# Decoder step on eight cores: where in a block the sample group's state transfers are issued, and the place of the last sums of squares

### What is the reference?

```python
def layer(x, mem_k, mem_v, conv_prev, pool_prev, pos, ...):      # twice, for prompt and for sample
    h = rmsnorm(x, norm_g)
    hc, bc, cc, gc, hp, gp, q, ga, mc, mp, ma = jnp.split(h @ w_in, idx, axis=-1)
    u_ext = concatenate([conv_prev, cc * hc], axis=1)            # conv_prev: the last 2 rows
    y_conv = sum(conv_w[k] * u_ext[:, k:k + t] for k in range(3))
    conv_br = (bc * y_conv * silu(gc)) @ w_br_conv
    p_ext = concatenate([pool_prev, hp], axis=1)                 # pool_prev: the last 15 rows
    mixed = causal_multiscale_pool(p_ext, pos)                   # windows 2, 4, 8, 16, less hp
    pooled = einsum('btgc,gcd->btgd', mixed, pool_w) * pool_scale
    pool_br = (pooled * silu(gp)) @ w_br_pool
    att_br = (softmax(q @ mem_k.T / 16) @ mem_v * silu(ga)) @ w_br_att
    merged = sigmoid(mc) * conv_br + sigmoid(mp) * pool_br + sigmoid(ma) * att_br
    return x + merged @ w_out, u_ext[:, -2:], p_ext[:, -15:]     # x, new conv state, new pool state
# x_prompt (8, 2048, 1024), x_sample (128, 4, 1024), 2 layers; at the end y = rmsnorm(x, final_norm_g)
```

### Which lines change?

The steps `stc` and `str` of `st_p` move, in blocks 2 and 3, from behind the attention steps to the head of the block. In the plan they now stand in front of the steps of `late`, which hold the stores of y and the reload of x in block 2. In block 3's output projection the sum of squares of the previous tile comes after chunk 3 instead of chunk 2, and the final multiplications of the previous tile come after chunks 4 and 7 instead of 3 and 6.

```diff
         prev = {P1a: P0, P1b: P1a, S0: P1b}.get(t)
         if j == 7:
             nsq(t, outs[t.col], "S" if t is S0 else "aA%d" % (t.col // 512))
-        if prev and j == (7 if t is S0 else 2):
+        if prev and j == (7 if t is S0 else 3):
             nsum(prev, "aA%d" % (prev.col // 512))
-        if prev and t is not S0 and j in (3, 6):
-            fins[j] = nmul(prev, None, outs[prev.col], True, 0 if j == 3 else 4, 4 if j == 3 else 8)
-            if j == 6:
-                store_y(prev, 1, [fins[3], fins[6]])
+        if prev and t is not S0 and j in (4, 7):
+            fins[j] = nmul(prev, None, outs[prev.col], True, 0 if j == 4 else 4, 4 if j == 4 else 8)
+            if j == 7:
+                store_y(prev, 1, [fins[4], fins[7]])
@@
         if sample:
             sample_heads(l)
+            P.add("stc", l=l, done=P.dma_done("ucS"))
+            P.add("str", l=l, src="st_p", after=None, done=P.dma_done("out_st_p%d" % l))
         w_of = {}
         for n_, (t, hh) in enumerate(items):
@@
-        if sample:
-            P.add("stc", l=l, done=P.dma_done("ucS"))
-            P.add("str", l=l, src="st_p", after=None, done=P.dma_done("out_st_p%d" % l))
         conv_no[0] = 0
         for j in range(0 if bno else FIRST, 8):
```

### What does the profiler show before the change?

One profiled execution on the slowest core, in us unless ns is written; L12 is line 12 of the kernel. 1 busy time (PEld: TensorE's weight loads), 2 busy tenths in 40 slices (PEclk: granted clock), 3 DMA queues, 4 the chain that ended last, 5 costly groups with the idle time before them and its releaser, 6 DMA issues.

```text
span 1973.8 us, 35596 instructions; the slowest of 8 cores (1959.6 to 1973.8 us)
## 1 busy us (share of the span) xinstructions
PE 1916.5 (97%) x12040; PEld 949.5 (48%) x12040; DVE 1012.9 (51%) x1877; ACT 608.5 (31%) x1278; POOL 383.4 (19%) x900
## 2 busy tenths in 40 slices
PE   6999999999999999999998999999999999999997
PEld 2555544444454444444544555444545555544445
DVE  4556564333656564333564657433355665753335
ACT  3454232112551132112562223211145422321113
POOL 1122222111111222111111233111111222321100
PEclk9999999999999999999998999999999999999999
DMA  8867967444435447447698788844454678864422
GB/s 180 127 108 102 154 87 105 78 75 64 64 58 83 62 68 106 76 75 147 100 201 159 134 137 141 129 75 71 70 97 76 118 126 139 146 111 67 74 44 92
DMA packets 112462, 203.67 MB, mean 103 GB/s; under 512 B 17184, under 2 KB 28192, under 8 KB 112160
## 3 DMA queue, kind: packets, MB, share of 16 engines
q0 software_dynamic: 85248, 169.91, 55.1%
q1 hardware_dynamic: 27040, 31.49, 6.1%
HBM read 357.45 MB, written 15.21 MB: 189 GB/s over the span
## 4 chain that ended last, share of the span: by engine, by line
PE 86%; DMA 6%; DVE 4%; ACT 2%; issue 2%; DVEq 0%; SPq 0%; ACTq 0%; POOL 0%; POOLq 0%
PE bank L722 56%; PE bank L713 28%; DMA scr<-st_p 2%; DMA aC<-x_p 1%; DMA y_p<-xT 1%; PE bank L733 1%; DMA ucS<-st_c 1%; DVE hT L1062 1%; PE bank L821 1%; DVE xT L1062 1%; PE bank L864 1%; DMA xT<-x_p 0%; DVE scr L1147 0%; DVE scr L1136 0%; DVE aP L1169 0%
## 5 line engine op out<-in xcount | busy, mean ns | idle before, releaser
L722 PE MATMUL bank<-hT,wring 128*128 128x512 bf16 (+1 forms) x7008 | 1316.9, 343 | 11.7 <-DVE scr L1108 7.2
L722 PEld LDWEIGHTS bank<-hT,wring 128*128 128x128 bf16 x7008 | 590.2, 98 | 658.3 <-issue 21.9
L1246 POOL DMA_DIRECT2D wring<-w_in x352 | 187.8, 543 | 785.2 <-PE bank L713 521.7
L1021 ACT ACTIVATE scr<-bank 128x512 f32<-128x512 f32 (+1 forms) x240 | 125.2, 522 | 551.3 <-PE bank L722 551.3
L1214 DVE TENSOR_TENSOR scr<-bank,scr 128x512 f32<-128x512 f32 x160 | 95.6, 598 | 278.3 <-PE bank L713 275.9
L713 PE MATMUL bank<-mgR,wring 128*128 128x512 bf16 (+2 forms) x832 | 133.5, 320 | 0.6 <-DVE xT L1227 0.6
L713 PE MATMUL bank<-aC,wring 128*128 128x512 bf16 (+1 forms) x640 | 127.8, 343 | 4.1 <-DVE aP L1169 4.1
L713 PE MATMUL bank<-aP,wring 128*128 128x512 bf16 (+1 forms) x640 | 127.3, 342 | 2.4 <-DVE aP L1169 2.4
L1212 DVE TENSOR_TENSOR scr<-bank,scr 128x512 f32<-128x512 f32 (+1 forms) x80 | 47.8, 597 | 155.1 <-PE bank L713 147.3
L713 PE MATMUL bank<-aA,wring 128*128 128x512 bf16 (+1 forms) x640 | 127.3, 342 | 0.0
L713 PEld LDWEIGHTS bank<-mgR,wring 128*128 128x128 bf16 x832 | 73.6, 99 | 58.9 <-issue 0.7
(11 more groups left out here) (131 smaller groups left out, 1602.9 us busy)
## 6 DMA issues: line engine op xcount, KB each, us to landing
wring<-w_in POOLq DMA_DIRECT2D x352, 256.0 KB, 7.1
mgR<-ck POOLq DMA_DIRECT2D x32, 512.0 KB, 7.6
mgR<-cv POOLq DMA_DIRECT2D x32, 512.0 KB, 7.8
wring<-w_kv POOLq DMA_DIRECT2D x32, 256.0 KB, 12.5
wring<-w_bc POOLq DMA_DIRECT2D x32, 256.0 KB, 5.5
wring<-w_bp POOLq DMA_DIRECT2D x32, 256.0 KB, 6.3
wring<-w_ba POOLq DMA_DIRECT2D x32, 256.0 KB, 5.5
wring<-w_o POOLq DMA_DIRECT2D x32, 256.0 KB, 4.7
```

Source lines behind the costliest of these rows:

```text
L722: ins_ = pe.matmul(out, wgt(block_no, kc), hT[:, kc, t.col:t.col + t.n], start=(kc == 0), stop=(kc == KC - 1))
L1021: a.activation(out=sg[:, 0:n], in_=bk(st, 0)[:, 0:n], func=AF.Sigmoid).then_inc(mine, 1)
L1246: g.dma_start(out=wring[:, issued % RING, 0:src.shape[1]], in_=src).then_inc(dsem["W%d" % (issued % RING)], 16)
```

### What were the times without the change?

| | |
|---|---|
| median, lowest, highest of 3 runs | 1979.31, 1976.16, 2151.91 us |
| profiled execution: time, span of the slowest core | 1975.35, 1973.8 us |
| spans of the eight cores | 1959.6 to 1973.8 us |
| granted clock of the eight cores | 0.993 to 0.995 |
| PE busy (share of the span) | 1916.5 us (97%) |
| DVE, ACT, POOL busy | 1012.9, 608.5, 383.4 us |
| `ucS<-st_c`: transfers, size, median to landing | 2, 128.0 KB, 14.7 us |
| `o_pls<-st_p`: transfers, size, median to landing | 2, 704.0 KB, 15.2 us |
| `aC<-x_p` and `aP<-x_p`: size, time to landing | 2048.0 KB each, 29.3 and 32.4 us |
| block 1 ends, block 2 begins (by the chain) | about 943 us |

### What happened to the run time?

Change in run time: -0.26%.

The changed kernel takes 1973.5 us against 1979.38 us for the kernel before (medians of 22 runs each; some executions run with the cores of one die at a lower clock and take longer, and the ratios and means below leave them out); the ratio is 0.9974, with a 95% interval of 0.9967 to 0.998, so by the ratio 4.0 to 6.5 us faster, with 5.1 us in the middle. The profiled execution took 1976.74 us, with a span of 1975.2 us on its slowest core (core 4). So it was slower than the profiled execution of before (1975.35 us), although the kernel is faster: two single executions cannot be set against each other by their spans, and what follows compares stretches of them.

What follows compares the result with a forecast made beforehand. TensorE, busy for 97% of the span, was taken to bound the kernel, so only its waits count. 7.3 + 1 - 1.5 = 6.8 us less, from 1979.3 to about 1972.5 us, range 1966 to 1981.

Steps and rivals of the forecast that it cites:

- The stall: Block 2: issuing the convolution state over 100 us earlier removes TensorE's 5.87 us wait and some low-clock loss, 7.3 us together.
- the tail: End of kernel: later sums and final multiplications remove most of TensorE's 2.5 us wait for squares, some returns; 1 us net.
- The clock, half of 2.9 us: Block 2, 32 matmuls behind the wait: of 2.9 us lost at the low clock, perhaps half goes.
- Nothing from block 3: Block 3: SyncE has no stores of y or reloads of x ahead of the state, so the move is worth nothing.
- The cost: Head of block 2: early transfers sharing engines with the first fetch of x delay it 0 to 4 us, likeliest 1.5 us.
- the danger named in the forecast: Block 2: the copy's short runs hold both fetches of x back 12 us or more, TensorE waiting throughout: about 1984 us.

### Why was the prediction right, and which of its terms were off?

The forecast was 6.8 us less, 1972.5 us, in a range of 1966 to 1981 us. Measured: 1973.5 us, 5.1 us less (4.0 to 6.5). The direction and the mechanism held; the sizes of the terms did not. The stall was taken 3.0 us too high and the tail 1.4 us too low (with the load moved alone the kernel took 4.3 us less, with the sums moved alone 2.4 us less), and that these two errors offset each other is luck. The range also holds the time of the kernel before, so that the measured time fell into it tests little.

**The main cause.** In block 2 the load of the convolution state stood, in SyncE's order, behind the stores of y, the wait for them to land and the reload of x. On the core where these came latest it was issued at 1050.84 us and landed 17.35 us later, GpSimd waited 17.94 us for it and TensorE 5.87 us. Moved alone to the head of the block, the load made the kernel 4.3 us faster (ratio 0.9978, 0.9968 to 0.9988), and none of the 32 cores in four profiled kernels that have it there stalls; with load and copy left in place 5 of the 16 cores of two profiles lost 5 to 10 us. The late issue decides it: in the kernel before every core issues the 704 KB copy right behind the load, and the six cores that issued the load by 1042.9 us kept TensorE waiting 0.8 us at most, where the two that issued it near 1051 us stalled. The copy behind the load, which the forecast does not name, has a share: with the copy moved alone the load landed 12.6 us after its issue on average instead of 15.3, one core of eight still waited 3.69 us, and the kernel took 0.9994 of the time of before (0.9979 to 1.0008).

**The stall, forecast at 7.3 us: mis-sized, as a term of the metric.** It was read from one core: 5.87 us of wait and half of 2.9 us at the low clock. That core lost more than that: its stretch from the first store of y to the second copy of the state took 91.2 us, where unstalled cores take 81.2, so 10 us. Of these 8.6 us are the wait and the slow matmuls behind it. But the metric is the slowest of eight, and six of the eight never stalled. Take the stall away and the next core sets the time. Over 32 executions of the kernel before, the slowest core was 7.8 us above the mean of the eight; with the load moved alone it was 4.8 us above, and the mean fell by 1.3 us. 3.0 and 1.3 make the 4.3 us measured. The page shows only the slowest core; the table of all cores' spans (1974 and 1968 us on the two stalled ones, 1960 to 1967 on the rest) would have given the ceiling before the run.

**The clock, half of 2.9 us: all of it hung on the stall.** The forecast kept half because the clock was already low ahead of the wait. It was, at the projection before: 8.84 us for 32 matmuls at a granted clock of 0.80, and the slowest core of the changed kernel shows the same, 8.80 us at 0.80, without a stall. But the 32 matmuls behind the wait took 9.81 us at a granted clock of 0.72 on the stalled core, and 7.07 us on each of the 38 unstalled cores of the seven profiles whose matmul records are complete (granted 1.00). So 2.7 us came with the wait and went with it. (The 6.92 us of the forecast is the same work as the chain shows it; the timeline has 7.07 us.)

**Nothing from block 3: right.** There no reload of x stands ahead of the load; in the kernel before it went out at 1231 to 1244 us, over 300 us ahead of its use, and in the changed kernel at 1233 to 1241 us.

**The tail, forecast at 1 us: right in kind, about half of what came.** The wait of 2.5 us for the squares went and 1.9 us of waits for the additions behind the final multiplications came, while the multiplications got done earlier: from the last addition of the 512-column tile to the last multiplication 28.8 us instead of 30.2 on the slowest cores, which is 1.4 us. That slowest core is the worst of its kind: on average over 24 cores with the later sums and 32 without, the same work is 1.9 us shorter. The sums moved alone measured 2.4 us (ratio 0.9988, 0.9978 to 0.9998), and these every core has, so the slowest core gets them whole.

**The cost, forecast at 1.5 us by a late first fetch: size about right, and the place right; that the early transfers make the first fetch late is not shown.** The load went out right behind the two fetches of x, at 908 to 912 us, as said, and the copy at 916 to 928 us, later than said, because SyncE took 6.4 to 15.8 us to issue the load. The stretch from the first fetch to the first store of y grew from 88.04 us (16 cores without them) to 89.09 us (16 cores with both), so by 1.05 us, and by 4.9 us on single cores. On the slowest core of the changed kernel the first fetch did hold TensorE up, as forecast. Its waits from 900 to 960 us:

```profile
ACT aA L931 <- DMA aC<-x_p: 13.1, 1, 13.1
...
ACT aA L931 <- DMA aP<-x_p: 4.9, 1, 4.9
PE bank L732 <- ACT aA L931: 2.0, 1, 2.0
```

The stretch grows by what the first fetch takes beyond 28.1 us to land, to within 0.1 us on 51 of 56 cores; of the 1.05 us of growth 0.96 are of the first fetch and 0.09 of the second. With nothing beside it the first fetch lands later than 28.1 us on 4 of 16 cores, with load and copy on 8 of 16. But that is partly the spread between cores; what clearly follows the traffic is the second fetch: 27.0 us to landing with nothing beside it, 31.1 us with load and copy, 35.3 us with a second copy, while the first fetch took 24.8, 27.1 and 26.4 us. With the second copy the kernel was slower than before, ratio 1.003 (1.0003 to 1.0056, from four executions on another chip, where the change itself was not timed): the danger named in the forecast, fetches held back by the early transfers, is real for the second fetch, which on three cores of eight then cost 1.8 to 4.8 us. The Trainium skill, page "DMA: Bandwidth & Descriptors", section "Queues, rings and completion order", says that on each DMA engine descriptors are consumed in ring order, but that a later one may finish its write before an earlier one. If the order were all, what is issued behind the fetches would not delay them. The traces agree for the first fetch as the copy doubles (27.1 and 26.4 us), and do not for the second (31.1 and 35.3 us); but the order says nothing of the load on the memory, and no run here shows that the rule fails.

**What stays open.** Whether the copy moved early costs anything in the time of the whole kernel: the load alone moved measured 0.9978 and load and copy moved 0.9983, with overlapping intervals. Whether the early transfers delay the first fetch. How much of a stall the copy behind the load makes, beyond the 2.7 us by which the load lands later with it. And why the stores of y, whose landing holds SyncE up, take 12 us longer on some cores than on others; no run took that apart.

### What carries over to other kernels?

A small load that a hot path needs does not belong behind a store that the issuing engine must see landed: 128 KB that could have been ready 100 us ahead made TensorE wait 4 and 6 us on two cores of eight, because in front of it stood stores that landed late there. A wait also costs what the clock loses behind it: 5.87 us of wait and 2.7 us of slower matmuls. To see that, the same matmuls have to be compared by their place in the order, not by what stands nearest in time. When the metric is the slowest core, look at the same stretch on all cores before pricing a wait: a wait on every core is worth its length, a wait on a few cores is worth only the distance to the next one. And an early slot is not free: what is moved there competes with what was already issued there, so move the small load and leave the large copy that nobody waits for.

### What did the runs show of the hardware that was not expected?

- The same program, with the same transfers, needed 24 us on one core and 36 us on another from issuing the second pair of stores of y to the reload that waits for them, within one execution of the kernel before: 1011.5 to 1035.3 us on core 5, 1014.0 to 1049.9 us on core 6. Stalls that depend on it come and go by core and execution.
- Behind two fetches of 2048 KB, SyncE itself took 15.55 us to issue a load of 128 KB (909.51 us, the slowest core of the changed kernel; 6.4 to 15.8 us over its eight cores), where it took 0.5 to 3.3 us at its old place in the kernel before. The issue ended at 925.06 us, ahead of the landing of the first fetch at 934.43 us; what it waited for is not shown.
- Behind a wait of 3.7 to 7.2 us TensorE took 8.5 to 9.9 us for 32 matmuls of 512 columns that take 7.07 us on the 38 unstalled cores with complete records; the granted clock over them was 0.72 on the core with the 5.87 us wait and 1.00 on two unstalled ones.
